# Chunk 0 of a hybrid decoder layer: three shifted taps of four recurrent tiles as float32 matmuls, gate copies and four squares on VectorE, and a new order of the work

**Profiler page.** One profiled execution on the slowest core, in us unless ns is written; L12 is line 12 of the kernel. 1 busy time (PEld: TensorE's weight loads), 2 busy tenths in 40 slices (PEclk: granted clock), 3 DMA queues, 4 the chain that ended last, 5 costly groups with the idle time before them and its releaser, 6 DMA issues.

```text
span 1572.9 us, 25421 instructions; the slowest of 8 cores (1569.8 to 1572.9 us)
## 1 busy us (share of the span) xinstructions
PE 1505.3 (96%) x6913; PEld 676.4 (43%) x6913; DVE 1148.5 (73%) x1751; ACT 892.9 (57%) x1461; POOL 87.7 (6%) x304
## 2 busy tenths in 40 slices
PE   6769999999999999999999999999999999999997
PEld 2323443444444444444444444444444444444444
DVE  4786689548995689847997479955899468965536
ACT  5883884258842587427862388524984268622213
POOL 2120110000100000000100000000000000000000
PEclk9879999999999999999999999999999999999999
DMA  9996998936699773447444474354634454424542
GB/s 164 239 220 140 234 235 205 208 124 219 169 225 246 236 251 122 155 160 238 151 150 159 148 254 148 121 185 164 223 131 145 171 194 148 140 82 161 198 150 81
DMA packets 46377, 279.04 MB, mean 177 GB/s; under 512 B 5152, under 2 KB 7200, under 8 KB 20128
## 3 DMA queue, kind: packets, MB, share of 16 engines
q1 hardware_dynamic: 40768, 241.77, 45.7%
q0 software_dynamic: 5472, 35.65, 14.3%
HBM read 269.02 MB, written 44.04 MB: 199 GB/s over the span
## 4 chain that ended last, share of the span: by engine, by line
PE 70%; DVE 11%; issue 8%; ACT 5%; DMA 4%; DVEq 1%; POOL 0%; ACTq 0%; SPq 0%; POOLq 0%
PE bank L743 43%; PE bank L687 17%; PE bank L715 8%; DMA s_fring<-wf 2%; ACT s_rg L749 2%; DVE s_ybf L882 2%; DVE s_acc L882 2%; DMA s_x<-x 1%; DVE s_rt L882 1%; DVE s_x L1028 1%; ACT s_z L749 1%; DMA s_mring<-ws 1%; DVE s_rg L946 1%; DVE s_nAF L914 1%; PE bank L696 1%
## 5 line engine op out<-in xcount | busy, mean ns | idle before, releaser
L743 PE MATMUL bank<-s_hTb,s_fring 128*128 128x512 bf16 x2048 | 461.4, 379 | 2.3 <-DVE s_rt L882 1.8
L743 PE MATMUL bank<-s_z,s_fring 128*128 128x512 bf16 (+1 forms) x2112 | 455.0, 373 | 2.5 <-ACT s_z L749 2.2
L687 PE MATMUL bank<-s_hTa,s_mring 128*128 128x512 bf16 x1664 | 391.7, 384 | 12.8 <-DVE s_hTa L882 5.4
L749 ACT ACTIVATE s_z<-s_rt 128x512 bf16<-128x512 f32 x256 | 158.9, 627 | 274.7 <-DVE s_rt L882 274.3
L743 PEld LDWEIGHTS bank<-s_z,s_fring 128*128 128x128 bf16 x2112 | 206.4, 98 | 239.4 <-issue 5.5
L743 PEld LDWEIGHTS bank<-s_hTb,s_fring 128*128 128x128 bf16 x2048 | 200.1, 98 | 244.7 <-issue 4.3
L1028 DVE TENSOR_TENSOR s_x<-bank,s_x 128x512 f32<-128x512 f32 (+1 forms) x264 | 175.9, 670 | 117.6 <-PE bank L743 116.1
L687 PEld LDWEIGHTS bank<-s_hTa,s_mring 128*128 128x128 bf16 x1664 | 162.9, 98 | 220.4 <-issue 31.4
L882 DVE SCALAR_TENSOR_TENSOR s_rt<-bank,s_nB 128x512 f32<-128x512 f32 x256 | 175.1, 687 | 92.0 <-PE bank L743 87.5
L749 ACT ACTIVATE s_rg<-s_rg 128x1024 f32<-128x1024 f32 (+1 forms) x240 | 171.4, 734 | 34.9 <-DVE s_rg L882 31.1
L749 ACT ACTIVATE s_sq<-s_x 128x512 f32<-128x512 f32 (+1 forms) x161 | 95.5, 607 | 155.9 <-DVE s_x L1006 85.1
(11 more groups left out here) (104 smaller groups left out, 1118.9 us busy)
## 6 DMA issues: line engine op xcount, KB each, us to landing
s_fring<-ws SPq DMA_DIRECT2D x104, 1024.0 KB, 4.9
s_mring<-ws SPq DMA_DIRECT2D x47, 1024.0 KB, 6.6
s_fring<-wf POOLq DMA_DIRECT2D x28, 1024.0 KB, 16.4
s_mring<-ws SPq DMA_DIRECT2D x28, 768.0 KB, 4.4
ws<-s_fring SPq DMA_DIRECT2D x20, 1024.0 KB, 16.3
s_x<-x SPq DMA_DIRECT2D x32, 512.0 KB, 8.7
y<-s_x SPq DMA_DIRECT2D x28, 512.0 KB, 4.6
ws<-s_mring SPq DMA_DIRECT2D x3, 1024.0 KB, 10.0
```

The costliest lines, as they stand in the source:

```text
L687: mm = e.matmul(bank_of(c, pos)[:], lhsT=wv[:, pos % 4, k, :], rhs=hTa[:, k, :], start=(k == 0), stop=(k == 7))
L743: mm = e.matmul(bank[:, cols], lhsT=wv[:, k, f0:f0 + 128], rhs=rhs, start=(k == 0), stop=(k == 7))
L749: return e.activation(out=out, in_=in_, func=func, **kw)
```

**Starting point.**

| | us |
|---|---|
| median of three runs | 1574.49 |
| the three runs | 1574.49, 1572.81, 1576.1 |
| the profiled execution | 1574.47 |
| its span on the slowest core (the fastest: 1569.8) | 1572.9 |
| TensorE busy | 1505.3 (96%) |
| VectorE busy | 1148.5 (73%) |
| ScalarE busy | 892.9 (57%) |

**Reference program.**

```python
def block_diag_linear(x, w, b):
    ...
def rg_lru(x, w_a, b_a, w_x, b_x, lam):
    r = jax.nn.sigmoid(block_diag_linear(x, w_a, b_a).astype(jnp.float32))
    i = jax.nn.sigmoid(block_diag_linear(x, w_x, b_x).astype(jnp.float32))
    log_a = -LRU_C * r * jax.nn.softplus(-lam.astype(jnp.float32))
    a = jnp.exp(log_a)
    mult = jnp.sqrt(-jnp.expm1(2.0 * log_a))
    bx = mult * (i * x.astype(jnp.float32))
    ...

def reference(x, ...):
    for l in range(DEPTH):
        h = rmsnorm(x, norm_mix_g[l])
        u = jnp.einsum('bsd,dc->bsc', h, w_in[l])
        gate_b, gate_c, v, x_r, g = jnp.split(u, split_pts, axis=-1)
        y_conv = gate_b * causal_dwconv(gate_c * v, conv_w[l])
        xr = causal_dwconv(x_r, rnn_conv_w[l]) + rnn_conv_b[l]
        y_rnn = rg_lru(xr, w_a[l], b_a[l], w_x[l], b_x[l], lru_lambda[l])
        y_rnn = y_rnn * jax.nn.gelu(g)
        y = jnp.concatenate([rmsnorm(y_conv, g_norm_conv[l]),
                             rmsnorm(y_rnn, g_norm_rnn[l])], axis=-1)
        x = x + jnp.einsum('bsc,cd->bsd', y, w_out[l])
        h = rmsnorm(x, norm_mlp_g[l])
        z = jnp.square(jax.nn.relu(jnp.einsum('bsd,df->bsf', h, w_mlp_in[l])))
        x = x + jnp.einsum('bsf,fd->bsd', z, w_mlp_out[l])
    return rmsnorm(x, final_norm_g)
```

**Patch.** In chunk 0 the recurrent tiles 4 to 7 no longer have three tap steps on VectorE. A `cnv` step on TensorE multiplies the three shifted views of the tile by diagonal 128x128 float32 matrices that hold the tap weights, adding them up in the bank that the `xr` unit had, and VectorE adds the bank to the tile that ScalarE wrote (scaled by the last tap, plus bias). That bank is free again after this addition and not after ScalarE's second copy. The twelve diagonals (three loads of 128x512 float32, 256 KB each) go into the three `sq` tiles. All eight `xrb` copies of chunk 0 and its four `sqC` squares run on VectorE instead of ScalarE. The order of the work is new in START; the rows with the most movement are shown, one `-` and one `+` line each.

```diff
+CONV_0 = 4
...
 START = {
-    ('pre', 0): (-0.29, 1.62, 26.04, 40.27, 53.41, 57.47, 68.91, 72.50),
-    ('sqA', 0): (9.41, 9.93, 10.93, 11.35, 11.87, 13.47, 13.92, 13.99),
-    ('xr', 0): (17.23, 22.44, 33.48, 38.14, 49.76, 53.26, 59.87, 63.09),
-    ('gc', 0): (18.82, 38.73, 62.32, 84.43),
-    ('taps', 0): (20.91, 25.99, 38.31, 41.76, 53.82, 57.57, 66.85, 84.61),
-    ('v', 0): (26.65, 51.01, 64.46, 84.77),
-    ('xrb', 0): (25.05, 30.57, 43.35, 45.68, 59.46, 61.79, 69.95, 87.55),
-    ('bd', 0): (27.04, 32.56, 44.92, 49.11, 60.48, 67.68, 72.55, 90.66),
-    ('ex', 0): (28.19, 36.92, 46.30, 50.75, 66.59, 69.20, 88.63, 90.85),
-    ('cv', 0): (30.48, 53.26, 76.23, 85.36),
-    ('sqC', 0): (48.53, 79.17, 99.87, 109.48),
-    ('ldX', 1): (45.32, 45.42, 45.99, 46.09),
-    ('sqA', 1): (55.49, 59.25, 61.94, 62.54, 63.74, 64.73, 66.90, 68.08),
-    ('hnA', 1): (90.99, 92.25, 92.91, 93.57, 94.23, 94.89, 95.55, 96.82),
-    ('gelr', 1): (106.47, 106.50, 107.11, 107.72, 111.31, 116.21, 116.82, 117.42),
...
+    ('pre', 0): (0.89, 2.67, 25.67, 29.77, 41.46, 46.66, 58.87, 69.78),
+    ('sqA', 0): (-7.61, 3.52, 5.46, 5.59, 7.21, 7.73, 8.71, 9.06),
+    ('xr', 0): (17.94, 23.27, 33.13, 39.88, 49.76, 53.77, 58.80, 65.54),
+    ('gc', 0): (21.67, 40.85, 61.56, 76.18),
+    ('taps', 0): (26.32, 27.38, 40.75, 42.29, 57.54, 69.49, 70.18, 80.46),
+    ('v', 0): (27.28, 52.02, 70.71, 77.88),
+    ('xrb', 0): (28.70, 32.01, 45.54, 46.27, 59.89, 70.82, 71.59, 81.84),
+    ('bd', 0): (29.61, 32.92, 46.34, 48.94, 59.67, 73.96, 80.90, 88.65),
+    ('ex', 0): (30.40, 36.06, 47.36, 49.90, 62.41, 77.89, 87.31, 93.98),
+    ('cv', 0): (29.96, 54.27, 73.10, 83.49),
+    ('sqC', 0): (53.87, 78.41, 99.91, 100.05),
+    ('ldX', 1): (52.13, 52.31, 55.78, 55.88),
+    ('sqA', 1): (65.05, 66.61, 69.29, 69.89, 70.38, 71.22, 76.07, 77.28),
+    ('hnA', 1): (86.53, 87.19, 87.86, 88.52, 89.18, 90.47, 90.50, 91.16),
+    ('gelr', 1): (93.69, 100.88, 101.48, 103.30, 104.29, 107.49, 107.92, 109.31),
...
+    ('lddg', 0): (32.77,),
+    ('cnv', 0): (54.54, 63.46, 66.06, 76.02),
...
     if kind == "add":
         return [i for i in range(72) if i % 16 >= 8 or i >= 64]
+    if kind == "cnv":
+        return range(4, 8)
     if kind == "adF" and c == LAST:
         return [i for i in range(16) if i % 8 > 0]
     return range(1, 8) if kind[:2] == "ad" else range(72)
...
     x_d = nc.dram_tensor("x", [NC, 128, 8, T], F32, kind="ExternalInput").ap()
     wf_d = nc.dram_tensor("wf", [NBLK, 128, 4096], F32, kind="ExternalInput").ap()
     bd_d = nc.dram_tensor("bd", [128, 1024], F32, kind="ExternalInput").ap()
+    dg_d = nc.dram_tensor("dg", [3, 128, 512], F32, kind="ExternalInput").ap()
     pv_d = nc.dram_tensor("pv", [128, NPV], F32, kind="ExternalInput").ap()
     y_d = nc.dram_tensor("y", [NC, 128, 8, T], F32, kind="ExternalOutput").ap()
     ws_d = nc.dram_tensor("ws", [NBLK, 128, 4096], BF16, kind="Internal").ap()
...
         bdst = gl[:, 0:2, :].rearrange("p a (b c) -> p (a b) c", c=64)
 
 
-        d_pv, d_bd = sem("d_pv"), sem("d_bd")
+        d_pv, d_bd, d_dg = sem("d_pv"), sem("d_bd"), sem("d_dg")
         d_kept = [sem(f"d_kept{i}") for i in range(NBLK)]
         d_mc = [sem(f"d_mc{i}") for i in range(NMIXB)]
 
...
         g_set, v_set, a_set = sem("g_set"), sem("v_set"), sem("a_set")
 
         p_win, p_wo, p_W, p_bd, p_sum = sem("p_win"), sem("p_wo"), sem("p_W"), sem("p_bd"), sem("p_sum")
+        p_cnv = sem("p_cnv")
 
         a_sq, a_ln = sem("a_sq"), sem("a_ln")
-        a_sqA, a_sqR, a_sqC = sem("a_sqA"), sem("a_sqR"), sem("a_sqC")
+        a_sqA, a_sqR = sem("a_sqA"), sem("a_sqR")
         a_first = {k: sem("a_first" + k) for k in "ABFRC"}
         a_rs = {k: sem("a_rs" + k) for k in "ABFRC"}
         a_gel, a_xh, a_tap, a_xrb = sem("a_gel"), sem("a_xh"), sem("a_tap"), sem("a_xrb")
...
         a_gc, a_z = sem("a_gc"), sem("a_z")
 
         v_hnA, v_hb, v_tap, v_st1, v_mul, v_scan = (sem("v_" + k) for k in ("hnA", "hb", "tap", "st1", "mul", "scan"))
-        v_sqA = sem("v_sqA")
-        v_gel, v_y = sem("v_gel"), sem("v_y")
+        v_sqA, v_sqC = sem("v_sqA"), sem("v_sqC")
+        v_gel, v_y, v_xrb = sem("v_gel"), sem("v_y"), sem("v_xrb")
         v_cv, v_ct, v_cy, v_ysR, v_ysC = (sem("v_" + k) for k in ("cv", "ct", "cy", "ysR", "ysC"))
         v_wo, v_rl, v_add, v_fin, v_sq = (sem("v_" + k) for k in ("wo", "rl", "add", "fin", "sq"))
 
...
         a_0 = [a[:] for a in a_t] + [X[2][:, k, :] for k in (6, 7)]
 
 
-        direct = {("sqA", 0): (a_sqA, zb), ("sqR", 0): (a_sqR, zb), ("sqC", 0): (a_sqC, ybf[:, 8:12, :]), ("sqA", 1): (v_sqA, hTb)}
+        direct = {("sqA", 0): (a_sqA, zb), ("sqR", 0): (a_sqR, zb), ("sqC", 0): (v_sqC, ybf[:, 8:12, :]), ("sqA", 1): (v_sqA, hTb)}
 
         def acc_of(c, i):
             return acc_0[i % NACC_0] if c == 0 else acc_t[(8 * c + i) % NACC][:]
...
                     elif kind == "ldbd":
                         e.wait_ge(d_x[0][3], 16)
                         e.dma_start(out=bdst, in_=bd_d.rearrange("p (a c) -> p a c", c=64)).then_inc(d_bd, 16)
+                    elif kind == "lddg":
+                        e.wait_ge(d_mc[3], 16)
+
+                        for k in range(3):
+                            e.dma_start(out=sq[k][:], in_=dg_d[k]).then_inc(d_dg, 16)
                     elif kind == "ldM" and NMIXB * c + i >= NMIXB + 2:
                         load_mix(NMIXB * c + i)
                     elif kind == "ldW":
...
                         e.wait_ge(v_gel, 8 * c + i + 1)
                     elif kind == "gel":
                         e.wait_ge(a_gel, 8 * c + i + 1)
+                    elif kind == "xr" and c == 0 and i >= CONV_0:
+                        e.wait_ge(v_tap, 3 * i + 3)
                     elif kind == "xr":
                         e.wait_ge(a_tap, 8 * c + i + 1)
                     elif kind == "gc":
...
                                 e.wait_ge(v_hnA, 8 * c + k + 1)
                             mm = e.matmul(bank_of(c, pos)[:], lhsT=wv[:, pos % 4, k, :], rhs=hTa[:, k, :], start=(k == 0), stop=(k == 7))
                         mm.then_inc(p_win, 1)
+                    elif kind == "cnv":
+                        bank = bank_of(c, POS[c]["xr", i])
+                        if i == CONV_0:
+                            e.wait_ge(d_dg, 48)
+                        e.wait_ge(a_tap, i + 1)
+                        e.wait_ge(g_pre, i + 1)
+                        for k in range(3):
+                            g, at = divmod(3 * (i - CONV_0) + k, 4)
+                            mm = e.matmul(bank[:], lhsT=sq[g][:, 128 * at:128 * at + 128], rhs=xh_t[i % NXH][:, k:k + T], start=(k == 0), stop=(k == 2))
+                        mm.then_inc(p_cnv, 1)
                     elif kind == "bd":
                         J = 8 * c + i
-                        e.wait_ge(a_xrb, J + 1)
+                        if c == 0:
+                            e.wait_ge(v_xrb, i + 1)
+                        else:
+                            e.wait_ge(a_xrb, J - 7)
                         if J > 0:
                             e.wait_ge(a_ex, 2 * J)
                         else:
...
                         act(tmp8[:], pv[:, PV_LAM:PV_LAM + 8], AF.Exp, scale=-1.0).then_inc(a_set, 1)
                         e.wait_ge(a_set, 1)
                         act(tmp8[:], tmp8[:], AF.Ln, bias=1.0).then_inc(a_set, 1)
-                    elif kind in SQUARES and (kind, c) != ("sqA", 1):
+                    elif kind in SQUARES and (kind, c) not in (("sqA", 1), ("sqC", 0)):
                         if kind == "sqA":
                             e.wait_ge(d_x[c % 3][i // 2], 16 * (c // 3 + 1))
                             src = X[c % 3][:, i, :]
...
                             e.wait_ge(d_pv, 16)
                         act(acc_of(c, i), bank_of(c, pos)[:], AF.Identity, scale=pv[:, PV_RW + 24 + i:PV_RW + 25 + i],
                             bias=pv[:, PV_RB + i:PV_RB + i + 1]).then_inc(a_tap, 1)
-                    elif kind == "xrb":
+                    elif kind == "xrb" and c > 0:
                         e.wait_ge(v_tap, 3 * J + 3)
-                        if J >= 2:
-                            e.wait_ge(p_bd, J - 1)
+                        e.wait_ge(p_bd, J - 1)
                         act(xrb[i % 2][:], acc_of(c, i), AF.Copy).then_inc(a_xrb, 1)
                     elif kind == "ex":
                         e.wait_ge(p_bd, J + 1)
...
                             if m >= 2:
                                 e.wait_ge(p_sum, m - 1)
                             e.tensor_tensor(out=ssum[m % 2][:, cols], in0=acc, in1=sq[n % NSQ][:, cols], op=ALU.add).then_inc(v_sq, 1)
+                    elif kind == "sqC" and c == 0:
+                        ready, tiles = direct[kind, c]
+                        e.wait_ge(v_cy, i + 1)
+                        e.tensor_tensor(out=tiles[:, i, :], in0=yc[:, i, :], in1=yc[:, i, :], op=ALU.mult).then_inc(ready, 1)
                     elif kind == "sqA" and c == 1:
```

(132 more changed lines are left out.)

79 lines of the change are left out of this document (7 added, 72 removed), and 44 rows, old and new, of the table START.

**After the run.** Change in run time: +0.87%.

The changed kernel takes 1590.11 us in the median of five runs (1632.85, 1585.41, 1590.99, 1586.65, 1590.11). The ratio to the kernel before is 1.0087, with a 95% interval of 1.0052 to 1.0122: it is slower by 0.87%, some 13.7 us (0.0087 x 1574.5). The forecast of 1570.5 us, 4 us less than before, missed in direction and size.

The account below looks back on a forecast made before the run. TensorE, busy 232 of 240 us from 160 us on, was taken to carry chunk 0's change to the end. Order -4, ScalarE -3, TensorE +2, later input +1: 4 us less, 1570.5 us, range 1564 to 1577.

Parts of the forecast that it names:

- the load of the diagonals: Loads ahead of chunk 1's input: 0.79 MB more, 4.7 us of a full DMA stretch at 167 GB/s, charged +1 us.
- a later input: Chunk 1's input, partly behind the added loads, was to land later: +1 us at the end.
- the carry from chunk 0 to the end: From 160 us on TensorE is busy 232 of 240 us, so the end follows whatever chunk 0 gives up or adds.
- The gain of the order: Ahead of chunk 1's squares VectorE idles 6.0 us; work put ahead of them should remove some 4 us: -4.
- The 3 us of ScalarE: In chunk 0 ScalarE's sum falls by 7.5 us as copies and squares leave it, perhaps 3 on the path: -3.
- The float32 matmuls: Twelve more on TensorE near the gaps at 60 to 80 us: at least 2.6 us, 10 allowed, +2 charged.
- The way to the other side: Banks held until VectorE adds them, later input, VectorE late at 100 to 120 us: 1578 us; slower had chance 0.21.

**Why the prediction was wrong.**

**The main cause** of the slowdown was not in the prediction at all: in chunk 1, small copies of GpSimd's came to stand behind a load that waits for a store, and ScalarE waited for them; with these copies alone put back the ratio fell from 1.0087 to 1.0031. GpSimd does two things from one queue: it issues the loads of the MLP's weights, which wait until a store out of the same buffer has landed, and it makes small copies (three positions, 0.2 us) that carry the convolution's history from chunk to chunk. In the kernel before, chunk 1's first history copy stood behind such a load too, but it was done 1.5 us or more before ScalarE came for it on every core. Core 4 of that kernel (start, length, what; in brackets the idle time before it and what ended it; ScalarE's write over the tile, which has to wait for the copy, is the ACT line):

```profile
168.54 0.53 POOL L1060 DMA_DIRECT2D s_fring<-wf  x1 [20.52 <-DMA ws<-s_fring]
169.06 0.20 POOL L1084 COPY s_histB<-s_xh 128x3 f32<-128x3 f32 x1
...
170.80 0.58 ACT L749 ACTIVATE s_xh<-bank 128x512 f32<-128x512 f32 x1
...
173.81 0.53 POOL L1060 DMA_DIRECT2D s_fring<-wf  x1 [3.60 <-PE bank L743]
```

The new order puts chunk 1's history copies 7 to 13 us later in its table, and with that chunk 1's first one went behind the next load too, which in the kernel before was issued 3.0 us after ScalarE's write had started, on every core. Now ScalarE came first, on every core. On core 4 of the changed kernel the timeline of GpSimd reads:

```profile
170.04 0.35 POOL L1120 COPY s_xh<-s_histB 128x3 f32<-128x3 f32 x1
175.56 0.53 POOL L1100 DMA_DIRECT2D s_fring<-wf  x1 [5.17 <-DMA ws<-s_fring]
176.09 0.20 POOL L1124 COPY s_histB<-s_xh 128x3 f32<-128x3 f32 x1
176.21 0.19 POOL L1120 COPY s_xh<-s_histB 128x3 f32<-128x3 f32 x1
```

The load waits 5.17 us for a store to land, the history copy stands behind it, and ScalarE, which must not write over the tile before it is copied, starts right after it:

```profile
176.38 0.60 ACT L777 ACTIVATE s_xh<-bank 128x512 f32<-128x512 f32 x1 [3.90 <-POOL s_histB L1124]
```

On core 3 GpSimd waited 2.80 us for the store and ScalarE 1.5 us for the copy (it went on at 170.5 us), and that core ended at 1571.9 us instead of 1583.8. Over the eight cores this first wait of ScalarE's is 1.3 to 4.8 us. On cores 1, 4 and 6 a second such wait follows at 232 to 234 us (0.6 to 2.4 us), behind a later load. With GpSimd's copies of chunk 1 alone put back, the first history copy runs ahead of that load, 13 us before ScalarE needs it. Core 4 of that kernel:

```profile
155.63 0.53 POOL L1072 DMA_DIRECT2D s_fring<-wf  x1 [8.00 <-DMA ws<-s_fring]
159.58 0.51 POOL L1096 COPY s_histB<-s_xh 128x3 f32<-128x3 f32 x1 [3.43 <-ACT s_xh L749]
170.88 0.19 POOL L1109 COPY s_histA<-s_cvh 128x2 f32<-128x2 f32 x1 [10.79 <-DVE s_cvh L995]
171.05 0.35 POOL L1096 COPY s_histB<-s_xh 128x3 f32<-128x3 f32 x1
...
173.38 0.58 ACT L749 ACTIVATE s_xh<-bank 128x512 f32<-128x512 f32 x1
...
176.81 0.53 POOL L1072 DMA_DIRECT2D s_fring<-wf  x1 [5.29 <-DVE s_acc L881]
```

and the ratio to the kernel before fell from 1.0087 to 1.0031: 0.56%, 8.8 us of the 13.7; the two intervals leave some 3 to 15 us. The stretch of chunk 1's mixer and chunk 0's MLP went from 144.1 us in the mean and 149.0 at most to 140.4 on every core. That chunk 0 ended 3.3 us later is not by itself what made cores late: with the whole order of chunk 1 as before, and chunk 0 still ending at 155.6 us, no core had the wait, and the stretch was 139.6 to 140.4 us.

**The second cause** is the load of the diagonals. The prediction priced it as 0.79 MB, 4.7 us of a full DMA stretch, and charged 1 us for a later input. With chunk 1's computation as before, the kernel took 1579.46 us with the load and 1573.79 us without it (beside 1573.12 and 1572.65 us of the kernel before on the same chips), and chunk 0's output projection ended 4.4 us earlier without it. The term was mis-sized by a factor of four or more, and the wrong wait was charged: not the next chunk's input was late, but the diagonals themselves. They took 18.4 us from issue to landing in the median while the DMA engines were full (share 1.01 over 40 to 60 us), TensorE, which works in order, waited 2.3 to 4.3 us for them, and its first group behind the wait took 4.51 us instead of 2.74, at a mean granted clock of 0.62, between the two levels of 1.2 and 2.4 GHz, after 2.3 us in which TensorE stood idle; without the load it had no such wait and the clock was 1.00. The Trainium skill says in "DMA: Bandwidth & Descriptors", section "Issuing engines are not separate DMA queues", that the DMAs of all issuing engines run on the same 16 DMA engines and interleave there; the trace agrees, as these loads, which SyncE issued, took 18.4 us for 256 KB each while GpSimd's weights made up most of what the engines moved (2.95 of 4.28 MB from 42 to 64 us).

**The sum of the two.** The ratio to the kernel before is 1.0087 for the change, 1.0047 with all of chunk 1's order as before, and 1.0000 without the load as well: 6.3 us for chunk 1's order and 7.4 us for the load. By other measures the first is 8.8 us (the history copies alone put back) and the second 5.2 us (1579.46 - 1573.79 less the 0.5 by which the kernel before differed on the two chips). These differences lie within the intervals, so 6 to 9 us are the copies' and 5 to 7 us the load's; which of the two is larger is not settled. What both left over, chunk 0's own new order with the moved work, is worth nothing that could be measured.

**The step that failed first** was the carry from chunk 0 to the end: "from 160 us on TensorE is busy 232 of 240 us, so the end follows whatever chunk 0 gives up or adds". TensorE was as good as full there because the order of before fitted, and the change replaced that order too. Of the numbers of START for chunk 1's computation 233 of 281 moved by less than 3 us, but GpSimd's copies of the recurrent tiles' history by 7 to 13 us, and the prediction read only the rows around chunk 0. The stretch from the end of chunk 0's output projection to the end of chunk 1's, put at no change, took 5.2 us more in the mean and 10 on the worst core. The late cores came from there.

**The gain of the order, 4 us,** did not come as put. The idle time before chunk 1's squares went from 6.0 us to none. But the squares themselves moved 12 us back (their last ends at 90.5 us in the mean, before at 78.3), the scan of the last recurrent tile went from 113.8 to 122.4 us, and the emptied gates of chunk 1 ended at 125.4 instead of 129.5 us. So the idle time went, but the work behind it came later. Part of that is the load's: without it the squares ended at 85.2 us and the scan at 117.2. What set the end of chunk 0 beyond that was not tried. Without the load of the diagonals chunk 0 ended 1.5 us earlier than before (151.2 against 152.7), and with chunk 1's order as before the time was equal to that of before (ratio 1.0000): that is all that chunk 0's order and the moved work gained together.

**The 3 us of ScalarE** were read from its sum. Between 40 and 60 us ScalarE was busy 16.5 us instead of 19.1, and it did not end chunk 0 sooner. How much of these 3 us was on the path by itself was not tried. In the new order without the moved work (taps on VectorE, copies and squares on ScalarE, no diagonals) chunk 0 ended at 163.3 us, 7.3 us later than with it, so moving the work does help once this order is given. In the old order the same moved work cost: chunk 0 ended at 161.3 us, 8.6 later than before. Order and moved work belong together, and neither has a price of its own.

**The float32 matmuls** were sized well. Each shows as two records. A tile's three matmuls are six records, which take 2.74 us at a granted clock of 1.00, the last one 0.59 of it, so they start 0.43 us apart and one matmul takes 0.86 us: 10.3 us for twelve at the full clock, where the estimate allowed 10. Two of the four groups ran at a clock of 0.62 and 0.63 and took 4.51 and 4.36 us, so all twelve took 14.4. Back to back bf16 matmuls of the same shape take 0.22 us (24 in 5.34). The Trainium skill says in "FP8 and Floating Point Precision", section "TensorE Precision Notes", that a true float32 matmul makes four passes through the array; the factor of 4 in the trace agrees with it. What share of them lay on the path, where 2 us were charged, was not measured; without the load of the diagonals it was no more than the order gave back.

**The way to the other side** that was named (1578 us, banks held and the later input) had one half right: the load was to blame for 5 to 7 us, though by the diagonals' own landing. The banks were not: TensorE waited 0.4 us in all, on every core, for a bank that VectorE's addition had to free.

**What to carry to other kernels.**

When an order is replaced, go through the queue of every engine that also issues DMAs: a short copy behind an issue that waits for a landing inherits the spread of that landing over the cores as soon as its margin (here 1.5 us) is used up, and the metric is the slowest of eight cores. A core-to-core spread that grew from 3 to 12 us in the profiled executions while the shares of busy time hardly moved was the sign of it here; compare the waits of a late core with those of an early one before reading the slowest core's page. And a small load into a stretch where the DMA engines are full cost here what its landing time and the work in order behind it made of it, 5 to 7 us, not the 1 us put for its bytes.

**What the runs showed that was not expected.**

- One stretch took 138.9 to 139.0 us on all eight cores in the order of before and 140.7 to 149.0 us in the new one, with the same instructions; with GpSimd's history copies back in their places it was 140.3 to 140.4 us.
- Removing most of TensorE's waits for the bf16 copies in chunk 1 (5.1 to 0.9 us on core 4), by four pairs of gate matmuls one unit later, shortened the stretch by 0.7 us only, 144.1 to 143.4: other waits grew in their place.
- Three loads of 256 KB landed 11.9 to 20.3 us after their issue while the DMA share was 1.01.
